# Choosing block 0's experts in pairs of heads, between the chunks of its query product

**Profiler page.** How to read it: one execution, slowest core, us unless ns; L and a number is a source line. 1 busy time by engine, 2 the same in 40 slices (tenths; PEclk the granted TensorE clock), 3 DMA queues, 4 the chain that set the end, 5 groups by cost and what they waited for, 6 DMA issues and landing times. The chain is left out here.

```text
span 3083.7 us, 26492 instructions
## 1 busy us (share of the span) xinstructions
PE 1913.1 (62%) x8413; PEld 800.5 (26%) x8413; DVE 1844.0 (60%) x4846; ACT 352.4 (11%) x790; POOL 2118.6 (69%) x2190
## 2 busy tenths in 40 slices
PE   8986963685787457766764346666786425333446
PEld 4455430333333222342231021123222102000001
DVE  1488868758847885694457764458438585553110
ACT  2222110102111010120010010012000100000000
POOL 0054557766776777677777777777777777777776
PEclk9986986886798768888886668887899656556679
DMA  7698999999999999999999999999999998999887
GB/s 258 219 395 296 387 357 344 383 401 382 386 402 392 331 363 399 400 356 392 402 375 372 327 345 388 389 401 362 377 391 346 351 356 316 350 347 338 294 295 238
DMA packets 384909, 1094.78 MB, mean 355 GB/s; under 512 B 85528, under 2 KB 91296, under 8 KB 384768
## 3 DMA queue, kind: packets, MB, share of 16 engines
q0 software_dynamic: 314032, 952.56, 83.1%
q1 hardware_dynamic: 68272, 131.60, 11.8%
q10 hardware_dynamic: 2464, 8.91, 0.8%
HBM read 1273.98 MB, written 9.44 MB: 416 GB/s over the span
## 5 line engine op out<-in xcount | busy, mean ns | idle before, releaser
L1101 DVE CUSTOM_DVE_ANT_0 ring<-ring,ps 128x1024 f32<-128x1024 f32 x1088 | 1299.7, 1218 | 871.9 <-DMA ring<-in_peer_u_dram,u_idx 846.8
L719 POOL DMA_INDIRECT ring<-in_peer_u_dram,u_idx x1088 | 1029.4, 946 | 491.9 <-issue 271.3
L1515 PE MATMUL ps<-ring,spread 128*32 128x512 f32 x4352 | 774.2, 820 | 906.7 <-DMA ring<-in_peer_v_dram,v_idx 886.9
L719 POOL DMA_INDIRECT ring<-in_peer_v_dram,v_idx x1072 | 1067.7, 996 | 359.2 <-issue 301.0
L1568 PE MATMUL ps<-wbuf,actT 128*128 128x512 f32 (+2 forms) x1536 | 692.3, 603 | 5.1 <-DMA wbuf<-in_w_in_dram 3.5
L1515 PEld LDWEIGHTS ps<-ring,spread 128*32 128x32 f32 x4352 | 149.0, 133 | 1440.2 <-DMA ring<-in_peer_v_dram,v_idx 882.7
L1568 PEld LDWEIGHTS ps<-wbuf,actT 128*128 128x128 f32 (+1 forms) x1536 | 285.2, 193 | 430.2 <-issue 424.2
L1786 PE MATMUL ps<-work,const 128*128 128x128 f32 (+1 forms) x512 | 77.1, 325 | 53.0 <-DVE work L1467 53.0
L796 ACT COPY spread<-weightT 128x16 f32<-128x16 f32 x64 | 14.0, 219 | 802.5 <-PE ps L1515 776.8
L1160 DVE MAX8 work<-work 128x8 f32<-128x128 f32 (+3 forms) x432 | 79.9, 254 | 41.2 <-ACT work L1015 39.0
L1164 DVE FIND_INDEX8 work<-work 128x8 uint32<-128x128 f32 (+3 forms) x432 | 104.0, 261 | 0.0
(11 more groups left out here) (208 smaller groups left out, 1187.2 us busy)
## 6 DMA issues: line engine op xcount, KB each, us to landing
wbuf<-in_w_in_dram SPq DMA_DIRECT2D x55, 1024.0 KB, 11.6
wbuf<-in_peer_w_q_dram SPq DMA_DIRECT2D x40, 1024.0 KB, 11.1
wbuf<-in_w_out_dram SPq DMA_DIRECT2D x20, 1024.0 KB, 11.4
ring<-in_peer_u_dram,u_idx POOLq DMA_INDIRECT x1088, 7.0
ring<-in_peer_v_dram,v_idx POOLq DMA_INDIRECT x1072
x_v<-x_scratch ACTq DMA_DIRECT2D x8, 512.0 KB
out_dram<-x_v ACTq DMA_DIRECT2D x8, 512.0 KB, 7.2
x_in<-in_x_prompt_dram SPq DMA_DIRECT2D x7, 512.0 KB, 23.9
```

The lines of the kernel that those rows point to most:

```text
L719: pool.indirect_dma_start(ring[:, at % RING, :], None, table, bass.IndirectOffsetOnAxis(ap=idx, axis=0), bounds_check=bound, oob_is_err=bo ...
L1101: ch.put(v_.tensor_tensor_reduce(out=row, in0=row, in1=ux_ps, scale=1.0, scalar=0.0, op0=ALU.mult, op1=ALU.add, accum_out=hidden[:, k:k + ...
L1515: mm = pe.matmul(ps[j:j + 32, B_ACC + c, :], spread[:, at:at + 32], tile[:, 512 * c:512 * c + 512], start=(t % 32 == 0), stop=(t % 32 == 3 ...
```

**Starting point.**

- median of 3 runs: 3080.7 us
- profiled execution's own time: 3085.46 us
- its span in the profile: 3083.7 us
- busy: TensorE / VectorE / ScalarE / GpSimd: 1913.1 / 1844.0 / 352.4 / 2118.6 us
- moved by DMA: 1094.78 MB, mean 355 GB/s
- DMA share, 100 to 125, 125 to 150, 150 to 175 us: 0.64, 0.44, 0.91
- DMA share, 200 to 250, 250 to 300, 300 to 350 us: 1.01, 0.71, 1.00
- granted TensorE clock, 125 to 150, 250 to 300 us: 1.00, 0.60

**Reference program.**

```python
def block(xblk):                              # 128 tokens
    q = (xblk @ w_q).reshape(128, 8, 2, 128)  # 8 heads, 2 halves
    s = einsum('thcd,hcnd->thcn', q, sub_keys)
    sv, si = top_k(s, 16)                     # of 128 keys, for each head and half
    cand = sv[:, :, 0, :, None] + sv[:, :, 1, None, :]
    cidx = si[:, :, 0, :, None] * 128 + si[:, :, 1, None, :]
    top_s, pos = top_k(cand.reshape(128, 8, 256), 16)
    expert = take_along_axis(cidx.reshape(128, 8, 256), pos, axis=-1)
    g = softmax(top_s)
    u = u_table[expert]                       # 128 rows of 4 KB for each token
    hid = gelu(einsum('thkd,td->thk', u, xblk))
    return einsum('thk,thkd->td', g * hid, v_table[expert])
...
y = rms_norm(x + peer(rms_norm(x)))
```

**Change tried.**

`SCHEDULE` gives phase 0 eight groups of U gathers, 32 in all, and phase 1 eight fewer. The similarities and transposes of two heads go between the query chunks, the top-k of block 0 is split into four passes of two heads, and the dots stand behind the second pass (12), the third (12) and the fourth (8). GpSimd waits for a pass at every 32nd gather. Block 0's projections, queries and transposed h2 move out of the ring into `wide`, blocks 1 and 2 transpose h in other PSUM banks, and some scratch tiles of the pick move.

```diff
 SCHEDULE = [
-    "-",
-    ("UUU UUUU - U UU - UUUU U - U UU U U UUUUUUU UUU - U - - UVVVVVVVVV - - V - - VVUU - VVU VU VUVUUVV "
+    "UUUUUUUU",
+    ("U UU - U UU - UUUU U - U UU U U UUUUUU UU VV V - V VVVVV - - V - - VVUU - VVU VU VUVUUVV "
      "UVU U UV"),
...
-        proj_of, pq_of = {0: early[:, 0:IN_W]}, {0: early[:, 0:HC * P]}
+        proj_of, pq_of = {0: wide[:, IN_W:2 * IN_W]}, {0: wide[:, IN_W:IN_W + HC * P]}
...
-                    if k == (SLOTS // 2 if b == 0 else 0):
+                    if b == 0 and k in (SLOTS // 4, SLOTS // 2):
+                        pool.wait_ge(first_experts, k // (SLOTS // 4) + 1)
+                    if k == (SLOTS // 4 * 3 if b == 0 else 0):
                         pool.wait_ge(expert_ready, 2 * b + 1)
...
@@ ScalarE, in the loop over query chunks @@
-                        if b == 0 and m in early_h:
-                            h_copied(early_h[m], following[early_h[m]])
+                        if b == 0:
+                            if m in (2, 3):
+                                sims_copied(0, m - 1, 1)
+                            query_copied(0, m, 0)
+                            if m in (0, 3):
+                                sims_copied(0, m, 1)
+                            if m == 0:
+                                for n, c in enumerate(following):
+                                    h_copied(n, c, 6 - 2 * n)
+                                load_first()
...
@@ VectorE @@
-                    for h0, h1 in ((0, PH // 2), (PH // 2, PH)) if b == 0 else ((0, PH),):
+                    for h0, h1 in (((h, h + 2) for h in range(0, PH, 2)) if b == 0 else ((0, PH),)):
...
                             ch.put(v_.tensor_copy(u_idx[0:T, b % UBUF, e0:e1], expert_f[0:T, e0:e1]),
                                    expert_ready if h1 == PH else first_experts)
+                            if h1 in (4, 6):
+                                th.upto(13 if h1 == 4 else 25)
...
                     if b == 0:
+                        th.upto(33)
                         experts_turned(0)
...
@@ TensorE, in the loop over query chunks @@
-                    if b0 == 0 and p in early_h:
-                        h_transposed(early_h[p], following[early_h[p]], h2T_ready, 2)
+                    if b0 == 0:
+                        if p == 0:
+                            h_transposed(0, following[0], keys_ready, 4, B0_A)
+                        elif p >= 2:
+                            first_similarities(p - 1)
+                        first_query(p)
+                        if p == 0:
+                            h_transposed(1, following[1], keys_ready, 2, B_UX)
+                        if p in (0, 3):
+                            first_similarities(p)
...
-                    for i in range(4):
-                        query_transposed(0, i, i)
-                    pe.wait_ge(pqT_ready, 4)
-                    for i in range(4):
-                        similarities(0, i, i)
-                    pe.wait_ge(sims_ready, 4)
...
```

More of the change, by code:

```diff
@@ L365, in w_place @@
             return wbuf[:, n % WRING, :].rearrange("p (k n) -> p k n", k=k)
-        early = ring[:, 2:5, :].rearrange("p r n -> p (r n)")
         keys_nat = ring[:, 5:7, :].rearrange("p r (c d) -> p (r c) d", d=PH * 16)
@@ L401, in hymba_peer_program @@
         g_rows = ring[0:KC, 10, 0:P]
-        h2T_0 = ring[:, 9, :].rearrange("p (k t) -> p k t", t=P)
+        h2T_0 = wide[:, 0:D].rearrange("p (k t) -> p k t", t=P)
         off[0] = 0
@@ L422, in hymba_peer_program @@
         spare = WORK - 3 * SLOTS
+        steps_u0 = work[:, spare:WORK].bitcast(U32).rearrange("p (s n) -> p s n", s=3)
         def picked(s, i):
@@ L454, in hymba_peer_program @@
         weightT = sb("weightT", [P, WTBUF, P])
+        steps_f0 = weightT[:, :, :]
         spread = sb("spread", [P, 2 * PIECE * 32 + 31])
@@ L568, in hymba_peer_program @@
         following = PHASES[1]
-        early_h = {1: 0, 2: 1}
         order = gather_order()
@@ L776, in item @@
                         act.wait_ge(sample_packed, 48)
-                    if b:
-                        ch.settle()
+                    ch.settle()
                     ch.put(copy(ux_ps, u_x[:, b % UXBUF, :]), ux_ready)
@@ L835, in squares_1, with h_copied @@
                     square_sum(b, g, ms1_ready, sd1_ready, sq1_ready)
-            def h_copied(g, b):
+            def h_copied(g, b, bank=0):
                 T = rows(b)
@@ L842, in h_copied @@
                     for k in range(4 * i, 4 * i + 4):
-                        ch.put(nc.scalar.activation(act_of[b][:, k, 0:T], ps[:, i, (k - 4 * i) * P:(k - 4 * i) * P + T],
+                        ch.put(nc.scalar.activation(act_of[b][:, k, 0:T], ps[:, bank + i, (k - 4 * i) * P:(k - 4 * i) * P + T],
                                                     ACT.Copy, scale=g_attnT[:, k:k + 1]),
@@ L1006, in _, with load_first @@
                     act.wait_ge(side_stored, 16 * 10)
+                def load_first():
+                    th.upto(1)
                 def query_copied(b, i, bank):
@@ L1042, in _ @@
                 if G == 1:
-                    for i in range(4):
-                        query_copied(0, i, i)
-                    for i in range(4):
-                        sims_copied(0, i, i)
                     act.wait_ge(cache_tr, 1)
-                    ch.put(copy(cache_kT[:], ps[:, B_UX, 0:P]), keys_ready)
+                    ch.put(copy(cache_kT[:], ps[:, B0_A, 0:P]), keys_ready)
                     projected(following, range(EARLY - 1))
@@ L1369, in arrival @@
                         if c % 4 == 0:
-                            dve.wait_ge(sims_ready, 4 * b + (4 if b == 0 else c // 4 + 1))
+                            dve.wait_ge(sims_ready, 4 * b + (c0 + c) // 4 + 1)
                     if b >= UBUF:
@@ L1405, in _ @@
                         flat_p = best_p[0:T, h0:h1, :].rearrange("p h k -> p (h k)")
-                        by8, by4, by2 = (steps_u[0:T, i, e0:e1] for i in range(3))
+                        by8, by4, by2 = ((steps_u if b else steps_u0)[0:T, i, e0:e1] for i in range(3))
                         row, col = (pos_f[0:T, s, e0:e1] for s in range(2))
-                        low, high = (steps_f[0:T, s, e0:e1] for s in range(2))
+                        low, high = ((steps_f if b else steps_f0)[0:T, s, e0:e1] for s in range(2))
                         if b:
@@ L1524, in transposed, with h_transposed @@
                 mm.then_inc(signal, 1)
-            def h_transposed(g, b, free, count):
+            def h_transposed(g, b, free, count, bank=0):
                 T = rows(b)
@@ L1531, in h_transposed @@
                 if b:
-                    pe.wait_ge(hT_ready, 2 * b)
+                    if not bank:
+                        pe.wait_ge(hT_ready, 2 * b)
                     pe.wait_ge(free, count)
                 for i in range(2):
-                    transposed(i, T, lambda c: x_of[b][0:T, (4 * i + c) * P:(4 * i + c + 1) * P], 4, h_tr)
+                    transposed(bank + i, T, lambda c: x_of[b][0:T, (4 * i + c) * P:(4 * i + c + 1) * P], 4, h_tr)
             def project(blocks, grp, chunks):
@@ L1810, in _ @@
                 if G == 1:
[L1811 to L1814, removed]
-                        query_transposed(0, i, i)
-                    pe.wait_ge(pqT_ready, 4)
-                    for i in range(4):
-                        similarities(0, i, i)
-                    pe.wait_ge(sims_ready, 4)
+                    pe.wait_ge(hT_ready, 4)
                     pe.wait_ge(cache_in, 64)
-                    pe.wait_ge(keys_ready, 4)
-                    transposed(B_UX, P, lambda c: cache_k[:], 1, cache_tr)
+                    transposed(B0_A, P, lambda c: cache_k[:], 1, cache_tr)
                     project(following, grp + 1, range(EARLY))
@@ L1825, in _ @@
                     pe.wait_ge(expert_ready, 1)
+                    pe.wait_ge(pqT_ready, 4)
                     transposed(0, P, lambda c: expert_f[:, :], 1, expert_tr)
```

**After the run.** The edit cost 0.53% of the run time.

The changed kernel takes 3098.51 us (median of 4 runs, 3091.77 to 3101.3) against 3081.82 us for the kernel before in the same session: a ratio of 1.0053, 95% interval 1.0035 to 1.0070. It is slower, by 16.7 us. The profiled execution took 3091.77 us, the least of the four, so its trace shows only part of the loss; a second profile of the same kernel, further down, shows the rest.

A forecast was written before the change was run, and what follows sets the result against it. It took VectorE to bound the kernel where the change acts: 4 us gained there, somewhat more where gathers bind, 8 us in all, kept by later phases, giving 3072 us, range 3058 to 3088.

The forecast's parts named there:

- the first top-k at 98 us: Block 0, similarities made right behind the first query chunk: first pair's top-k at about 98 us, against 124.65 us before.
- the first gather at 113 us: GpSimd in block 0: at about 14.6 us a pair, gathers start near 113 us, some 37 us earlier.
- the end of the 32 early dots at 197 us: VectorE: four pairs (58 us), 32 dots (37 us) and some 2 us of waiting end near 197 us.
- the resumption of w_in: TensorE goes on with w_in once the experts are turned, at 180.45 us before, and so about 16 us later.
- 44 dots done: When block 1's attention starts on VectorE, 44 dots are done in place of 28.
- sixteen dots are 18 us of VectorE: Sixteen more dots done before block 1's attention, worth 18 us of VectorE; net 4 us gained where VectorE binds.
- a net gain of some 8 us that the later phases keep: First phase: 4 us gained where VectorE binds, somewhat more where gathers bind; 8 us in all, kept by later phases.
- Block 1's attention was forecast for 228 us: VectorE starts block 1's attention near 228 us, 14 us late, the 33 us from w_in's resumption staying.
- The forecast's own rival: Attention chain of blocks 1 and 2 sets the first phase; TensorE's 14 us idle, less a few, passed on: 3090 us; slower 0.16.

**Why the prediction was wrong.**

The forecast was 3072 us with a range of 3058 to 3088 us; measured were 3098.5 us, 16.7 us slower than before. Its direction was wrong. The main cause of the loss is a part of the change for which the forecast had no term: block 0's weights and three V groups now stand inside the query product (w_q) of blocks 1 and 2, and that costs 12.8 us.

**What held.** It put the first top-k at 98 us (trace: 98.28), the first gather at 113 us (113.94), the end of the 32 early dots at 197 us (198.2), the resumption of w_in, the input product ahead of the attention of blocks 1 and 2, some 16 us late (18.1), and 44 dots done (44) when VectorE begins block 1's attention.

**The step that failed: "sixteen dots are 18 us of VectorE", so a net gain of some 8 us that the later phases keep.** It took VectorE for the limit of the first phase and counted dots and gathers as if their number set its length. The dots did leave VectorE: from 181 to 420 us it was busy 167.5 us in place of 205.9. But it spent the time waiting. Block 1's attention was forecast for 228 us on VectorE, 14 us late (16 us late by the forecast's own terms: it let w_in resume 16 us late and kept the 33 us from there). VectorE was free sooner: it had waited 7.66 us for TensorE and ScalarE when it began at 219.85 us, 6.3 us late, and waited another 5.44 us before its second operation, so that the scores came 12.4 us late (227.16 us against 214.72). Before block 1's top-k it stood idle for 18.35 and 16.17 us more.

The lead in gathers went the same way. In the order of `SCHEDULE`, U rows of block 1 come next after 48 V gathers of block 0, and they can be gathered only when block 1's experts are chosen; that stands at the end of w_in, attention, w_out, w_q and top-k. The gathers ran 36.4 us ahead at the first one and still 10.6 us ahead at the first V gather; at block 1's first U gather they were 10.0 us late, after GpSimd had waited longer than before for V sums (26.4 us in place of 5.2 up to 420 us) and then 11.78 us for the expert numbers.

The forecast's own rival, that the attention chain and not the dots sets the first phase, names a part of this; it was priced at 3090 us, and slower was given a chance of 0.16. It had the delay of the chain passed on whole. With weights and V groups back behind w_q and the rest of the change kept, w_q still started 13.0 us late, but block 1's first U gather came only 3.0 us late (459.6 us against 456.6), and the kernel lost nothing that can be measured.

**What it put at nothing, without a reason: the new schedule line of phase 1.** The diff moves block 0's last dots, its weights and three V groups into the w_q product of blocks 1 and 2. TensorE takes them in the order of its program, so it waited there 10.80 us for the weights and did V sums of 1.92 us between products: w_q took 74.7 us where it had taken 58.5. With that line alone put back in the old manner (weights behind w_q, V groups in the top-k stage, everything else of the change kept) w_q took 58.3 us and the kernel 3085.6 us, 1.0007 times the kernel before: 12.8 of the 15.5 us that the change lost in that session. With only the V groups put back it took 3094.0 us. Each against the kernel before in its own session, that is about 7 us for the wait for the weights and 6 us for the V groups, with uncertainties of the same size, so the split is rough.

**Right in size in part by luck: the late resumption of w_in.** The forecast charged it to VectorE alone, to the four passes of the top-k and the dots. VectorE does release w_in in the trace: TensorE waits 3.69 us for the copy behind the last dot. But TensorE itself was late. The early gathers share the DMA engines with the w_in loads, which then land in 20.8 us in place of 5.3 us, and TensorE idles 10.43 us for the first; its early products end at 194.6 us, only 4 us ahead of the turned experts. With the pairs kept and no early dots at all, w_in still resumed at 193.0 us and the kernel took 3096.5 us. With the first gather of that kernel held until one w_in product was done, the loads landed in 6.9 us, w_in resumed at 187.0 us and the time was 3088.2 us; the loss against the kernel before fell from 13.5 to 3.8 us. The Trainium skill says in "DMA: Bandwidth & Descriptors", section "Issuing engines are not separate DMA queues", that transfers issued from different engines run on the same DMA engines and interleave. The trace agrees, with 5.3 against 20.8 us.

**The sum, by measured medians against the 3083.0 us of the kernel before.** Choosing in pairs, with gathers that go out early into the w_in loads: +13.5 us (3096.5). Thirty-two dots done early, with weights and V groups behind w_q as before: -10.8 us (to 3085.6), so early dots are worth something, less than the 18 us claimed. Weights and V groups inside w_q: +12.8 us (to 3098.5). The main cause of the outcome is this last term: without it the change is neither faster nor slower; the first is why it is not faster. The clock, averaged over the whole span, does not explain the loss: the changed kernel and the kernel before were both granted 0.783 in that session.

What stays open: the part of the 13.5 us that is not contention. Holding the gathers left 3.8 us above the kernel before (3088.15 against 3084.36). Block 0's own w_q takes 4.4 us longer with transposes and similarities between its chunks, which would fit, but no run took that away alone. Nor did any run put more V gathers of block 0 ahead of block 1's U gathers, for which GpSimd waited 11.78 us.

**What to carry to other kernels.**

When work is brought forward, ask what the first thing is that can start only because of it, and follow the chain to that: here block 1's expert choice, not the number of gathers done. An item woven into an engine's stream of work costs its wait, not only its duration: the transpose of the weights takes 0.47 us, and TensorE stood still 10.8 us for it. Before starting transfers into an idle-looking stretch, look which loads on the path land there, and what they would take beside the new ones.

**What the runs showed of the hardware that was not expected.**

A load of 1 MB that landed in 5.3 us took 20.8 us beside indirect gathers that were issued 1.24 us apart. From 115 to 140 us the DMA share was 0.50 in the kernel before and 0.97 in the changed one.

One and the same program was granted different clocks in the same place: in two profiles of the changed kernel block 2's first state product starts at 285.50 and 285.30 us, after 0.50 in both in the stretch from 270 to 285 us, and then the stretch from 295 to 305 us is granted 1.00 in one, the full 2.4 GHz, and 0.59 in the other, mostly the 1.2 GHz level. TensorE had been busy 8.79 and 9.01 of the 10 us before. Pairs of matmuls there take 0.39 or 0.64 us, w_q starts 5.8 us apart, and the ends of the two spans lie 7.2 us apart (3089.9 and 3097.1 us): most of the difference between these two executions arises at that one place.
